# Gates and branch outputs of two transformer blocks computed with the tokens on the partitions

## The edit

Gates (`gate0`, `gate1`, `gt`) and branch outputs (`ya`, `yb`, `y`) go from the channel form to the token form with 512 columns, 4 units where there were 8. A bias now differs along the free axis, so ScalarE's activation can't add it: the bias row is loaded, broadcast to all partitions, into the buffer that the gate will take (`load_gate`), VectorE adds the bank to it, ScalarE takes the tanh in place, and VectorE combines it with the branch output. (The halving of the biases at the start goes.) The merged sums now have tokens on the partitions, so TensorE turns them (`merged_turn`, `m2_turn`), and the high and low parts are made from the turned banks. Three late steps are moved: the last three tiles of `down` are done for token half 0 and then for half 1, the final scaling `fn_finish` is done inside `fn_square` and `down_out` half by half, and `hn_col`/`hn_std` stand one tile later. The memory norm's steps stand one tile later, with four buffers where there were two, and its split one tile behind them. Counters and buffers follow.

```diff
-        for c in range(8):
-            unit("gate0", c, A["w_merge"], rows, c * UNIT, h)
+        for c in range(4):
+            unit("gate0", c, A["w_merge"], rows, c * WIDE, h, "token", WIDE)
             if c == 0:
                 unit("mix", 3, A["pool_mix"][3], (0, UNIT), 0, pooled[3])
-            else:
-                unit("ya", c - 1, A["w_pool_out"], (0, POOL_WIDTH), (c - 1) * UNIT, ypool)
-        unit("ya", 7, A["w_pool_out"], (0, POOL_WIDTH), 7 * UNIT, ypool)
-        for c in range(8):
-            unit("gate1", c, A["w_merge"], rows, D + c * UNIT, h)
+            unit("ya", c, A["w_pool_out"], (0, POOL_WIDTH), c * WIDE, ypool, "token", WIDE)
+        for c in range(4):
+            unit("gate1", c, A["w_merge"], rows, D + c * WIDE, h, "token", WIDE)
         for c in range(8):
             unit("gnsa", c, w_in, rows, C_GNSA + c * UNIT, h)
-        for c in range(8):
-            unit("yb", c, A["w_nsa_out"], rows, c * UNIT, o_split)
+        for c in range(4):
+            unit("yb", c, A["w_nsa_out"], rows, c * WIDE, o_split, "token", WIDE)
         for c in range(4):
             unit("wout", c, A["w_out"], rows, c * WIDE, merged, "token", WIDE)
...
-            for c in range(9):
-                if c < 8:
-                    unit("gt", 8 * br + c, w_in2, rows, C2_GATES + br * D + c * UNIT, xn)
-                if c > 0:
-                    unit("y", 8 * br + c - 1, w, (0, 1024), (c - 1) * UNIT, moving)
+            for c in range(4):
+                unit("gt", 4 * br + c, w_in2, rows, C2_GATES + br * D + c * WIDE, xn, "token", WIDE)
+                unit("y", 4 * br + c, w, (0, 1024), c * WIDE, moving, "token", WIDE)
...
+            place(LAST["ya", c - 1] if c else LAST["upool", 3], "load_gate0", c)
+            place(LAST["yb", c] + 1, "merged_turn", c)
+            place(LAST["yb", c] + 1, "merged_split", c)
+        place(LAST["ya", 3], "load_gate1", 0)
...
+        for n in range(12):
+            place(LAST["y", n - 1] if n else LAST["v2", 1], "load_gt", n)
+            if n >= 8:
+                place(LAST["y", n] + 1, "m2_turn", n - 8)
+                place(LAST["y", n] + 1, "m2_split", n - 8)
...
-        place(N_TILES - 1, "fn_finish", 0)
...
-            def xn_turn(c):
-                e.wait_ge(S["x2_scaled"], 2 * c + 2)
+            def merged_turn(c):
+                e.wait_ge(S["yb_dve"], 4 * c + 4)
                 if c >= 2:
-                    e.wait_ge(S["turned_lo"], 4 * (c - 2) + 4)
+                    e.wait_ge(S["turned_lo"], 4 * (c - 1))
                 else:
                     e.wait_ge(S["h1_mask"], 4 * HEADS)
                     e.wait_ge(S["h1_pt_act"], HEADS)
                     e.wait_ge(S["h1_out"], HEADS)
-                turn(c, lambda j, o: x2_scaled[c % 2][:, o, j * P:(j + 1) * P])
-
-            def hn_turn(c):
-                e.wait_ge(S["h_done"], 2 * c + 2)
+                turn(c, lambda j, o: mtmp[c % 2][:, o, j * P:(j + 1) * P])
+
+            def m2_turn(c):
+                e.wait_ge(S["y_dve"], y_count(8 + c))
                 if c >= 2:
-                    e.wait_ge(S["turned_lo"], KD + 4 * (c - 2) + 4)
+                    e.wait_ge(S["turned_lo"], 2 * KD + 4 * (c - 1))
                 else:
                     e.wait_ge(S["hm_exp"], M_HEADS)
                     e.wait_ge(S["hm_pt"], M_HEADS)
                     e.wait_ge(S["hm_out"], M_HEADS)
+                turn(c, lambda j, o: m2[:, o, (4 * c + j) * P:(4 * c + j + 1) * P])
...
-            for t in range(N_TILES):
+            for t in range(N_TILES - SLOTS):
                 work(t)
                 for name, i in beside[t]:
                     if name in steps:
                         steps[name](i)
+            for o in range(2):
+                for t in range(N_TILES - SLOTS, N_TILES):
+                    _, u, a = tiles[t]
+                    name, i, mv, form, n, use = units[u]
+                    src, hi, lo = parts_of(t)
+                    e.wait_ge(S[lo_ready(t)[0]], lo_ready(t)[1])
+                    wide_work(t, name, i, mv, use, hi, lo, src.shape[1], a, (o,))
...
-            def gate0_out(c, z):
-                th = evac_tmp[c % 2]
-                if c < 2:
-                    e.wait_ge(S["gp_done"], 4)
-                    e.wait_ge(S["halved"], 2)
-                else:
-                    e.wait_ge(S["ya_done"], c - 1)
-                e.activation(th[:, 0, :], z[:, 0, :], ACT.Tanh, bias=vec("b_merge", 2 * c), scale=0.5)
-                e.activation(th[:, 1, :], z[:, 1, :], ACT.Tanh, bias=vec("b_merge", 2 * c + 1), scale=0.5).then_inc(S["g0_tanh"], 1)
-
-            def gate1_out(c, z):
-                if c == 0:
-                    e.wait_ge(S["tile"], tile_done("ya", 7))
-                e.activation(gm1[:, 2 * c, :], z[:, 0, :], ACT.Tanh, bias=vec("b_merge", 16 + 2 * c), scale=0.5)
-                e.activation(gm1[:, 2 * c + 1, :], z[:, 1, :], ACT.Tanh, bias=vec("b_merge", 17 + 2 * c), scale=0.5).then_inc(S["g1_tanh"], 1)
+            def gate0_out(c):
+                for o in range(2):
+                    e.wait_ge(S["g0_add"], 2 * c + o + 1)
+                    e.activation(th1[:, o, :], th1[:, o, :], ACT.Tanh, scale=0.5).then_inc(S["g0_tanh"], 1)
+
+            def gate1_out(c):
+                for o in range(2):
+                    v = gm1[:, o, wide_cols(c)]
+                    e.wait_ge(S["g1_add"], 2 * c + o + 1)
+                    e.activation(v, v, ACT.Tanh, scale=0.5).then_inc(S["g1_tanh"], 1)
...
+            def pair_hi(of, c, group):
+                e.wait_ge(S["turn"], group + 1)
+                for b in range(2):
+                    e.activation(pair(of.hi, 2 * c + b), turned_bank(c, b), ACT.Copy).then_inc(S["turned_hi"], 2)
+
+            def merged_hi(c):
                 if c == 0:
                     e.wait_ge(S["o_lo"], 8)
                     e.wait_ge(S["h1_val"], HEADS)
-                e.wait_ge(S["yb_dve"], 2 * c + 2)
-                e.activation(pair(merged.hi, c), mtmp[c % 2], ACT.Copy).then_inc(S["merged_hi"], 1)
+                pair_hi(merged, c, c)
+
+            def m2_hi(c):
+                if c == 0:
+                    e.wait_ge(S["mo_lo"], 4)
+                    e.wait_ge(S["tile"], tile_done("y", 7))
+                pair_hi(m2_split, c, 8 + c)
...
+            def gt_out(n):
+                for o in range(2):
+                    e.wait_ge(S["gt_add"], 2 * n + o + 1)
+                    e.activation(th2[:, o, :], th2[:, o, :], ACT.Tanh, scale=0.5).then_inc(S["gt_tanh"], 1)
...
+            def load_gate(dst, name, at_):
+                n = dst.shape[2]
+                for o in range(2):
+                    e.dma_start(dst[:, o, :], A[name][:, at_:at_ + n].broadcast_to([P, n])).then_inc(S["d_gate"], 16)
+
+            def load_gate0(c):
+                e.wait_ge(S["ya_done"], 2 * c) if c else e.wait_ge(S["gp_done"], 4)
+                load_gate(th1, "b_merge", c * WIDE)
+
+            def load_gate1(_):
+                e.wait_ge(S["tile"], tile_done("ya", 3))
+                load_gate(gm1, "b_merge", D)
+
+            def load_gt(n):
+                e.wait_ge(S["y_dve"], y_count(n - 1)) if n else e.wait_ge(S["glu_done"], 4)
+                load_gate(th2, "gate_b", n * WIDE)
...
+                        e.wait_ge(S["fn_gain"], 6)
+                        e.wait_ge(S["tn_rstd"], 2 + o + 1)
+                        v = hres[:, o, 0:D // 2]
+                        e.activation(v, v, ACT.Copy, scale=row_rstd[3][:, o:o + 1]).then_inc(S["fn_out_act"], 1)
...
-            def ya_out(c, z):
-                e.wait_ge(S["g0_tanh"], c + 1)
-                e.wait_ge(S["tile"], tile_done("ya", c))
-                e.scalar_tensor_tensor(pair(ma, c), evac_tmp[c % 2], 1.0, z, ALU.add, ALU.mult).then_inc(S["ya_done"], 1)
+            def gate0_out(c):
+                e.wait_ge(S["d_gate"], 32 * (c + 1))
+                for o in range(2):
+                    e.tensor_tensor(th1[:, o, :], wide_full("gate0", c, o), th1[:, o, :], ALU.add).then_inc(S["g0_add"], 1)
+
+            def ya_out(c):
+                for o in range(2):
+                    e.wait_ge(S["g0_tanh"], 2 * c + o + 1)
+                    e.scalar_tensor_tensor(ma[:, o, wide_cols(c)], th1[:, o, :], 1.0, wide_full("ya", c, o), ALU.add,
+                                           ALU.mult).then_inc(S["ya_done"], 1)
+
+            def gate1_out(c):
+                e.wait_ge(S["d_gate"], 32 * 5)
+                for o in range(2):
+                    v = gm1[:, o, wide_cols(c)]
+                    e.tensor_tensor(v, wide_full("gate1", c, o), v, ALU.add).then_inc(S["g1_add"], 1)
...
+            def yb_out(c):
                 if c < 2:
-                    e.wait_ge(S["h1_flip"], HEADS)
+                    e.wait_ge(S["h1_val"], HEADS)
                     e.wait_ge(S["g1_tanh"], 8)
-                e.scalar_tensor_tensor(m, pair(gm1, c), 1.0, z, ALU.add, ALU.mult).then_inc(S["yb_dve"], 1)
```

(132 more changed lines are left out.)

132 lines of the change are left out of this document (50 added, 82 removed).

## What the kernel has to compute

```python
def first_block(x, ...):
    h = rmsnorm(x, norm_w)
    proj = h @ w_in
    ...
    y_a = (pool_mixer(u_pool, pool_mix, pool_scale) * silu(g_pool)) @ w_pool_out      # 1024 -> 2048
    y_b = (o_nsa * silu(g_nsa)) @ w_nsa_out                                          # 2048 -> 2048
    gm = sigmoid(h @ w_merge + b_merge).reshape(b, s, 2, D_MODEL)
    merged = gm[:, :, 0] * y_a + gm[:, :, 1] * y_b
    x = x + merged @ w_out

def second_block(x, mem, ...):
    xn = rmsnorm_2(h, mix_norm_g)
    proj = xn @ w_in
    u_conv, qkv, q_mem, gates = split(proj, SPLITS)
    y_conv = conv_module(u_conv, ...) @ w_conv_out                                   # 1024 -> 2048
    y_attn = chunk_attention(q, k, v, rel_bias) @ w_attn_out                         # 1024 -> 2048
    mn = rmsnorm_2(mem, mem_norm_g)
    kv = mn @ w_mem_kv
    y_mem = memory_attention(q_mem, km, vm) @ w_mem_out                              # 1024 -> 2048
    g = sigmoid(gates + gate_b).reshape(b, s, 3, d)
    merged = g[:, :, 0] * y_conv + g[:, :, 1] * y_attn + g[:, :, 2] * y_mem
    h = h + merged @ w_o
    hn = rmsnorm_2(h, ffn_norm_g)
    val, gt = split(causal_dwconv(hn @ w_up, ffn_conv_w, ffn_conv_b), 2)
    h = h + (silu(gt) * val) @ w_down
    return rmsnorm_2(h, final_norm_g)
```

## The kernel as it stood

| what | before |
|---|---|
| median of 3 runs | 2678.3 us (2675.76 to 2681.5) |
| profiled execution, its time / its span | 2678.31 us / 2676.5 us |
| TensorE matmuls (PE) | 2620.1 us, 98% |
| TensorE weight loads (PEld) | 2423.1 us, 91% |
| VectorE (DVE) | 1591.8 us, 59% |
| ScalarE (ACT) | 1232.5 us, 46% |
| GpSimd (POOL) | 280.9 us, 10% |
| DMA | 480.65 MB, mean 180 GB/s |
| chain that ended last | PE 92%, DVE 6%, ACT 1%, issue 1% |

### Its profile

The page is one execution under the profiler, slowest core; times in us unless marked ns, Lnnn a source line. Parts: engine busy times, 40 slices in busy tenths (PEclk is TensorE's granted clock), DMA queues, the critical chain, the costliest instruction groups (busy, mean ns, idle before and its releaser), DMA issues.

```text
span 2676.5 us, 41028 instructions
## 1 busy us (share of the span) xinstructions
PE 2620.1 (98%) x17876; PEld 2423.1 (91%) x17876; DVE 1591.8 (59%) x1649; ACT 1232.5 (46%) x1464; POOL 280.9 (10%) x282
## 2 busy tenths in 40 slices
PE   6999999999999999999999999999999999999998
PEld 6989999999999888989889999999788888888886
DVE  6545565444455655699755454555567764577754
ACT  3444354444443445464554344344455543455543
POOL 3600021001100010172000000000011100011100
PEclk8999999999999999999999999999999999999999
DMA  6566545445455755545544545556555555555553
GB/s 212 181 214 200 168 142 163 153 142 169 147 166 180 267 173 205 173 158 193 171 159 154 173 158 171 179 180 208 191 198 191 191 184 196 190 189 184 183 187 139
DMA packets 413555, 480.65 MB, mean 180 GB/s; under 512 B 7872, under 2 KB 357696, under 8 KB 413120
## 3 DMA queue, kind: packets, MB, share of 16 engines
q1 hardware_dynamic: 406512, 464.00, 52.8%
q10 hardware_dynamic: 5840, 10.88, 1.2%
q0 software_dynamic: 1024, 3.15, 0.4%
HBM read 473.80 MB, written 4.19 MB: 179 GB/s over the span
## 4 chain that ended last, share of the span: by engine, by line
PE 92%; DVE 6%; ACT 1%; issue 1%; DMA 0%; DVEq 0%; ACTq 0%
PE bank L584 23%; PE bank L586 23%; PE bank L585 23%; PE bank L647 12%; PE bank L648 6%; DVE conv_y L1743 2%; DVE w_lo L1396 1%; DVE sq L1597 1%; ACT w_hi L883 0%; PE bank L737 0%; PE bank L799 0%; PE bank L822 0%; PE bank L750 0%; PE bank L658 0%; PE bank L735 0%
## 5 line engine op out<-in xcount | busy, mean ns | idle before, releaser
L1396 DVE TENSOR_TENSOR w_lo<-w_raw,w_hi 128x2048 fp32r<-128x2048 f32 (+1 forms) x442 | 1001.8, 2268 | 757.3 <-ACT w_hi L883 756.8
L883 ACT ACTIVATE w_hi<-w_raw 128x2048 fp32r<-128x2048 f32 (+3 forms) x445 | 837.0, 1883 | 566.7 <-PE bank L586 487.9
L647 PE MATMUL bank<-hn,w_hi 128*128 128x512 f32 x1408 | 494.6, 397 | 0.0
L584 PE MATMUL bank<-h_hi,w_hi 128*128 128x256 f32 x1552 | 444.4, 286 | 14.2 <-DVE h_lo L1400 14.2
L585 PE MATMUL bank<-h_lo,w_hi 128*128 128x256 f32 x1552 | 440.7, 284 | 0.0
L586 PE MATMUL bank<-h_hi,w_lo 128*128 128x256 f32 x1552 | 440.7, 284 | 0.0
L584 PE MATMUL bank<-xn_hi,w_hi 128*128 128x256 f32 x1408 | 403.4, 287 | 8.9 <-DVE w_lo L1396 8.9
L585 PE MATMUL bank<-xn_lo,w_hi 128*128 128x256 f32 x1408 | 399.6, 284 | 0.0
L586 PE MATMUL bank<-xn_hi,w_lo 128*128 128x256 f32 x1408 | 399.5, 284 | 0.0
L648 PE MATMUL bank<-hn,w_lo 128*128 128x256 f32 x1408 | 393.5, 280 | 0.0
L647 PEld LDWEIGHTS bank<-hn,w_hi 128*128 128x128 f32 x1408 | 265.1, 188 | 63.8
(11 more groups left out here) (361 smaller groups left out, 4027.5 us busy)
## 6 DMA issues: line engine op xcount, KB each, us to landing
w_raw<-w_in SPq DMA_DIRECT2D x168, 1024.0 KB, 5.0
w_raw<-w_up SPq DMA_DIRECT2D x88, 1024.0 KB, 4.9
w_raw<-w_down SPq DMA_DIRECT2D x40, 1024.0 KB, 5.1
w_raw<-w_merge SPq DMA_DIRECT2D x32, 1024.0 KB, 5.5
w_raw<-w_nsa_out SPq DMA_DIRECT2D x16, 1024.0 KB, 5.4
w_raw<-w_out SPq DMA_DIRECT2D x16, 1024.0 KB, 5.4
w_raw<-w_mem_kv SPq DMA_DIRECT2D x16, 1024.0 KB, 5.4
w_raw<-w_o SPq DMA_DIRECT2D x16, 1024.0 KB, 5.1
```

Source lines behind the costliest of these rows:

```text
L584: e.matmul(dst, a, b, start=first, stop=True, skip_group_check=True)
L647: e.matmul(bank[:, :], hi[:, kk, cols], mv.both[:, a + kk, :], start=a + kk == 0, stop=True, skip_group_check=True)
L883: e.activation(hi, src, ACT.Copy).then_inc(S["w_hi"], 1)
L1396: e.tensor_tensor(lo, src, hi.bitcast(F32), ALU.subtract).then_inc(S["w_lo"], 1)
```

## Forecast, written ahead of the run

TensorE was taken to bound the kernel wherever the change acts. The sum was 2678.3 - 39 (form) + 8 (transposes) + 2 (short waits) - 2 (end) = 2647 us, between 2638 and 2658 us.

## On the chip

Change in run time: -1.7%.

| | before | after |
|---|---|---|
| median | 2677.03 us (2674.65 to 2681.5, 4 runs) | 2632.4 us (2630.73 to 2633.32, 4 runs) |
| profiled execution, time / span | 2678.31 / 2676.5 us | 2633.1 / 2631.2 us |
| matmuls (PE) | 17876 | 14868 |

The ratio is 0.9831, 95% interval 0.9814 to 0.9848: 44.6 us less. Forecast were 2647 us and 2638 to 2658 us, so the gain lies outside the range, on the far side.

A forecast was written before the change was run, and what follows sets the result against it.

The forecast's parts named there:

- The gain of the form: Gates and branch outputs of both blocks: 6144 narrow matmuls become 3072 wide ones, 37 to 41 us less, all on the path.
- The transposes: The two merged sums, now turned by TensorE: eight groups of eight transposes add 8 us on the path.
- Short waits for the biases and the longer evacuation, 2 us: Gate bias adds and bias loads, on engines about half busy: 2 us added for short waits.
- The strongest way to the other side: Bank handover between wide units stops TensorE 2.7 us at half of 40 units: 54 us, 2701 us; slower chance 0.04.
- The end, 2 us: Last three tiles done half by half take token half 0 out of the kernel's end: 2 us less.
- Moving the memory norm's parts is off the path.: Memory norm's moved steps: claimed to be off the path, with no term in the sum.

## Afterwards

### Why the change saved 45 us, and only 31 were forecast

**The main cause.** The products of the gates and branch outputs are bound by TensorE, and the wide form needs half the matmuls, each less than twice as long. In the traces three narrow matmuls follow in 0.360 us (0.1200 us each), three wide ones in 0.680 us (0.2267 us each): 0.0133 us less for each pair of narrow ones that becomes a wide one, 41 us for 3072 pairs, less 7.0 us for the eight groups of transposes. The whole change with its moved steps taken back took 2646.88 us against 2678.95 us, 32.1 us less (ratio 0.988, 0.9861 to 0.9898): that is the form. The steps moved alone, in the old form, took 2665.19 us, 13.8 us less (0.9949, 0.993 to 0.9968). The product of the two ratios is 0.9830; the whole change measured 0.9831.

**The gain of the form** was put at 37 to 41 us, from the counts of matmuls in 50 us and the pieces of the chain, and 39 us went into the sum. Right; the starts give 41 us. The steps between starts differ by 106.7 ns for 256 columns, which is one column a cycle at 2.4 GHz. What a matmul takes beyond its columns is then 13.3 ns in both forms (120.0 - 106.7 ns and 226.7 - 213.3 ns), and the wide form pays it half as often. The Trainium skill, "TensorE: Matmul & The Clock Gate", section "Back-to-back issue gap", gives for an isolated matmul a gap of N/2.4 + 2.5 ns at the full clock; by that the change would bring 8 us (an estimate from that page). The page does not offer that formula for a stream of weight loads and matmuls, and in this stream the traces differ from it and decide: 13.3 ns instead of 2.5 ns, and so 41 us.

**The transposes** were put at 8 us on the path and took 7.0 us (eight groups of 0.87 us); the splits behind them held up nothing. Right.

**Short waits for the biases and the longer evacuation, 2 us.** No wait in the list of TensorE's waits in the trace after names a gate, a bias load or a bank of a gate. About 1 us of short gaps did come: up to the second branch output the count gives 12.8 us (960 pairs) and the traces 11.5 to 12.0 us. The strongest way to the other side, a stop of 2.7 us at every second wide unit, came true at none of the 40. A gate's bank is released by VectorE's add alone, and the bank of a unit's first half is wanted again only 24 matmuls (5.4 us) later, behind the unit's last twelve and the next one's first twelve.

**The end, 2 us.** Right in kind, small: 3.1 us. With the end alone changed, the last matmul with `w_lo` started 8.4 us before the end of the span, where it was 11.5 us.

**"Moving the memory norm's parts is off the path."** This is the step that failed, together with two moves that the sum did not price at all. The wait was in the list before: TensorE's stop of 2.7 us on `x`, the residual sum that VectorE makes out of a finished bank. It was read as a matter of handing over banks, and what had made VectorE late was never asked. It was a ring of VectorE and ScalarE in which each weight tile's split waited for the memory norm's pair: 6.39 us a turn for a tile that TensorE finishes in 5.44 us. With the memory norm's part alone in the old kernel the stop was gone. The stretch from the second branch output to the memory keys took 179.8 us where it had taken 187.1 us, and 5.8 us of that are the part's; the rest is a half clock further ahead that this execution lacks. Its median time was only 2.1 us less, no more than noise: its execution had the slower pace and one more half clock later on, as the old code has them in some executions too. Turning x2 one tile later, alone, ended TensorE's stop of 3.4 us on the scaled x2 (93.2 us where it was 96.9 us to the next product). The column sum one tile later cut its stop from 3.2 to 1.5 us. All moved steps together were priced at 2 us, for the end, and measured 13.8 us (8.6 to 18.8): 12 of the 15 us that were missed. The other 3 us are the form's (29 us forecast, 32.1 us measured, 27.3 to 37.2), which is not clear of noise. The traces name what can lie behind them: 41 us for 39, 7.0 us of transposes for 8, shorter waits than the 2 us allowed, and the stop on `scores` in the attention of block two, which the form itself cut from 3.2 to 1.4 us. Why it did is open.

**The clock.** After its stops, TensorE was granted 1.2 GHz for a while: in the trace before 0.93 and 0.88 of full speed from 945 to 980 us, right behind the 2.7 us stop, which is some 3.4 us lost on top of it (0.07 x 15 + 0.12 x 20); with the memory norm's part alone 1.00 in the same place. In the kernel after, the mean clock is 0.995 where it was 0.991. Not each stop was followed by it in each execution, so what one stop costs in clock can't be told from one trace.

### What to carry to other kernels

Where TensorE is the limit, read every wait of it in the old profile, however short, and ask which ring of other engines made the releaser late; a step that is "off the path" by its busy time is on it when its turn of the ring takes longer than a tile. When a change bundles a new form with moved steps, price each move against the waits that it stands beside. And put the count of matmuls in a steady stretch of each form side by side: it gives the gain of a form within a few us.

### What the runs showed of the hardware

The pace of identical, unhindered matmuls is not always the same. In the up projection, pairs of a 512-column and a 256-column matmul followed each other in 0.3467 us or in 0.3533 us (579 or 567 matmuls in a window of 100 us, clock 1.00), steady through its first half. The quicker pace is just what the two forms take by themselves (0.2267 + 0.1200 us). The kernel before had the quicker pace in its trace, and the kernel with only its end changed, the same code up to there, had the slower one. The second half had the slower pace in every trace. Both quicker cases had a half clock on the first pairs behind the column sum, and so did one of the five slower ones; the cause is open. It is 4.7 us, more than several of the effects studied here, and it hides them when one execution is set beside another: the end alone gained 3.1 us at the end and was 5.8 us slower in time.

A stop of TensorE of about 3 us costs up to as much again in clock, and where and how long the half clock falls differs between executions of the same code. Behind the stop on the scaled x2 the trace before had none (1.00 from 1030 to 1040 us, 96.9 us for the stretch), and the kernel with only its end changed, the same code there, had one (0.83, 98.5 us). Behind the stop of 2.8 us on `o_lo` the first was granted 0.83 from 790 to 800 us, the second 0.66, and two other kernels with the same code up to there 1.00.
